# The rows of x and of the memory made on TensorE from their transposed parts instead of loaded

**Profile.** How to read it: one execution, slowest core, us unless ns; L and a number is a source line. 1 busy time by engine, 2 the same in 40 slices (tenths; PEclk the granted TensorE clock), 3 DMA queues, 4 the chain that set the end, 5 groups by cost and what they waited for, 6 DMA issues and landing times.

```text
span 350.6 us, 4540 instructions; the slowest of 8 cores (343.4 to 350.6 us)
## 1 busy us (share of the span) xinstructions
PE 306.8 (87%) x1900; PEld 189.1 (54%) x1900; DVE 86.4 (25%) x142; ACT 96.7 (28%) x157; POOL 12.7 (4%) x25
## 2 busy tenths in 40 slices
PE   2989968999999788799999997999996999967572
PEld 2858634786567456457774795766523666411110
DVE  2360414433530652570003433000203000000004
ACT  4240443523610652442115732211021112100000
POOL 3001000000030000004000000000000000000000
PEclk9989999999999996899999998999996999999997
DMA  7999999999999993799995999999999999999990
GB/s 178 271 337 348 298 360 334 345 299 329 340 342 355 306 327 115 264 312 339 341 357 212 311 300 338 350 338 353 335 353 346 343 338 301 346 343 348 344 375 30
DMA packets 16403, 109.60 MB, mean 313 GB/s; under 512 B 1888, under 2 KB 2144, under 8 KB 3712
## 3 DMA queue, kind: packets, MB, share of 16 engines
q1 hardware_dynamic: 15840, 107.49, 90.8%
q0 software_dynamic: 544, 1.82, 1.9%
HBM read 109.03 MB, written 0.28 MB: 312 GB/s over the span
## 4 chain that ended last, share of the span: by engine, by line
PE 57%; DMA 28%; ACT 5%; DVE 4%; issue 4%; SPq 1%; DVEq 0%; ACTq 0%
DMA raw<-stream 28%; PE acc L1026 18%; PE part L978 10%; PE acc L1009 5%; ACT w_hi L556 3%; PE part L997 3%; PE part L906 3%; PE part L907 3%; PE part L908 3%; PE turn L1070 2%; PE acc L1017 2%; PE part L987 2%; DVE w_lo L714 1%; PE turn L1050 1%; PE turn L906 1%
## 5 line engine op out<-in xcount | busy, mean ns | idle before, releaser
L1026 PE MATMUL acc<-raw,xo_raw 128*64 128x256 f32 x384 | 45.9, 384 | 4.2 <-DMA raw<-stream 4.2
L997 PE MATMUL part<-raw,h 128*64 128x512 f32 x128 | 30.5, 602 | 11.6 <-DMA raw<-stream 11.5
L1026 PEld LDWEIGHTS acc<-raw,xo_raw 128*64 128x64 f32 x384 | 25.8, 137 | 20.7 <-DMA raw<-stream 5.7
L714 DVE TENSOR_TENSOR w_lo<-raw,w_hi 128x2048 fp32r<-128x2048 f32 x11 | 25.2, 2292 | 24.9 <-ACT w_hi L556 24.8
L1026 PE MATMUL acc<-raw,x 128*64 128x256 f32 x256 | 31.3, 400 | 0.0
L997 PEld LDWEIGHTS part<-raw,h 128*64 128x64 f32 x128 | 8.0, 136 | 32.7 <-DMA raw<-stream 22.7
L1026 PEld LDWEIGHTS acc<-raw,x 128*64 128x64 f32 x256 | 18.5, 144 | 10.6 <-issue 3.2
L556 ACT ACTIVATE w_hi<-raw 128x2048 fp32r<-128x2048 f32 x11 | 21.0, 1905 | 7.7 <-PE acc L1009 7.0
L774 DVE SCALAR_TENSOR_TENSOR rows<-rows,part 128x512 f32<-128x512 f32 x2 | 1.4, 686 | 86.7 <-PE part L997 86.7
L978 PE MATMUL part<-xT_hi,w_hi 128*128 128x512 f32 x48 | 13.3, 434 | 1.4 <-ACT w_hi L556 1.4
L572 ACT ACTIVATE stage<-acc 128x256 f32<-128x256 f32 x20 | 7.6, 382 | 24.1 <-PE acc L1026 24.1
(11 more groups left out here) (165 smaller groups left out, 422.8 us busy)
## 6 DMA issues: line engine op xcount, KB each, us to landing
raw<-stream SPq DMA_DIRECT2D x99, 1024.0 KB, 20.6
raw<-stream SPq DMA_DIRECT2D x4, 512.0 KB, 18.6
raw<-stream SPq DMA_DIRECT2D x4, 256.0 KB, 5.0
band<-bias_rows POOLq DMA_DIRECT2D x2, 512.0 KB, 11.5
tables<-table POOLq DMA_DIRECT2D x1, 376.5 KB, 11.7
xo_raw<-xo SPq DMA_DIRECT2D x1, 264.0 KB, 16.7
rows<-x_rows POOLq DMA_DIRECT2D x1, 256.0 KB, 8.0
out<-rows SPq DMA_DIRECT2D x2, 128.0 KB, 1.7
```

Of the source, the lines that this page charges most:

```text
L714: dve.tensor_tensor(lo, raw[SLOT[c]][:], hi.bitcast(F32), ALU.subtract).then_inc(lo_ready, 1)
L997: mm = pe.matmul(dst[half_rows(j), :], lhs[:, 2 * half + k, :], tile(w, 2 * k + j), start=half == 0 and k == 0, stop=half == n - 1 and k == 1)
L1026: mm = pe.matmul(a[half_rows(j), 0:NH], lhs, w[:, k * NB + j * NH:k * NB + (j + 1) * NH], start=start, stop=stop)
```

**Starting point.**

| | us |
|---|---|
| median of 3 runs | 356.34 (355.31 to 356.68) |
| the profiled execution: time | 352.67 |
| the profiled execution: span of the slowest core | 350.6 |
| spans of the 8 cores | 343.4 to 350.6 |
| TensorE (PE) busy | 306.8 (87%) |
| weight loads (PEld) busy | 189.1 (54%) |
| ScalarE (ACT) busy | 96.7 (28%) |
| VectorE (DVE) busy | 86.4 (25%) |
| DMA, the stream's queue | 107.49 MB, 90.8% |
| share of the chain that ended last: PE, DMA | 57%, 28% |

**Task.**

```python
def token_mix(x, mem, ...):
    proj = x @ w_in                      # (512, 1024) @ (1024, 10240)
    c_h, c_b, c_c, dq, dk, dv, mq, gl = jnp.split(proj, IN_SPLITS, axis=-1)
    y = depthwise_conv3(c_c * c_h, conv_w)
    out_a = (c_b * y) @ w_conv_out
    # 8 heads, two score maps each, shared relative-position bias
    p = softmax(q1 k1 + bias) - lam * softmax(q2 k2 + bias)
    out_b = (rms_norm(p @ v, subln_g) * (1 - lam_init)) @ w_diff_out
    # 4 heads over the 256 rows of memory
    mk, mv = jnp.split(mem @ w_mem_kv, 2, axis=-1)
    out_c = (softmax(mqh @ mk) @ mv) @ w_mem_out
    ga, gb, gc = jnp.split(sigmoid(gl + b_gate), 3, axis=-1)
    return (ga * out_a + gb * out_b + gc * out_c) @ w_o

x = layer_norm(ALPHA * x + token_mix(...), ln1_g, ln1_b)
x = layer_norm(ALPHA * x + square(relu(x @ w_mlp1)) @ w_mlp2, ln2_g, ln2_b)
```

**Patch.** The row forms of x and of the memory are no longer in the stream: three chunks (xr twice, mr once) and their splits go. In their place 12 jobs stand in ORDER, `xr 0` to `xr 7` around the two chunks of ch1, and `mr 0` to `mr 3` behind the first chunk of dv0. A job multiplies 128 by 128 blocks of the high and of the low part of the transposed form with an identity matrix in fp32r, adding the two in a bank of `turn`: 8 products for 128 rows by 512 columns. ScalarE takes the high part from the bank, VectorE the low part, as the splits did. The transposed x stays in its place until the last of these jobs; the row form of x, the transposed memory, z, ym and px change places, and so do the buffers that join the stream there. The first two now join after `xr 7`, where it was the last job of scores.

```diff
--- before.py
+++ after.py
@@ -72,10 +72,10 @@
 chunk gl4 1; stage gl4; scores 6; diag 5; exp 6
 chunk gl5 0; fold gl4; scores 7; diag 6; exp 7; turn_p 4; turn_p 5; split ch1 0
 chunk cc1 0; diag 7; turn_p 6
-chunk gl5 1; stage gl5; turn_p 7; split xr 0
-chunk cc1 1; stage cc1; split ch1 1; split xr 1
-chunk ch1 0
-chunk ch1 1; stage ch1; fold gl5
+chunk gl5 1; stage gl5; turn_p 7
+chunk cc1 1; stage cc1; split ch1 1
+chunk ch1 0; xr 0; xr 1; xr 2; xr 3
+chunk ch1 1; stage ch1; xr 4; xr 5; fold gl5; xr 6; xr 7
 chunk cb1 0; mix_x 0; conv_turn 1; mix_x 1
 chunk cb1 1; stage cb1; mix_x 2; mix_x 3
 chunk out0_0 0; mix_x 4; fold cb1; mix_x 5
@@ -83,8 +83,8 @@
 chunk mk0 0; z_stage 0 0; fold out0_0
 chunk mk0 1; z_stage 0 1; z_fold 0 0
 chunk mk1 0; z_stage 1 0; z_fold 0 1
-chunk mk1 1; z_stage 1 1; z_fold 1 0; split mr 0
-chunk dv0 0; z_fold 1 1
+chunk mk1 1; z_stage 1 1; z_fold 1 0
+chunk dv0 0; z_fold 1 1; mr 0; mr 1; mr 2; mr 3
 chunk dv0 1; stage dv0; m_scores 0
 chunk dv1 0; m_scores 1
 chunk dv1 1; stage dv1; att_turn 0; m_turn 0; m_turn 1
@@ -147,7 +147,7 @@
     return [tuple(int(w) if w.isdigit() else w for w in step.split()) for step in steps if step.strip()]
 
 
-SPECIAL = ("xT", "xr", "mT", "mr")
+SPECIAL = ("xT", "mT")
 SCHEDULE = read_schedule(ORDER)
 
 SPLITS = [("xT", 0), ("dk0", 0)] + [s[1:] for s in SCHEDULE if s[0] == "split"]
@@ -162,7 +162,7 @@
 HI_NO = {s: i for i, s in enumerate(HI_ORDER)}
 
 
-JOIN_AFTER = [("scores", HEADS - 1)] * 2 + [("chunk",) + HI_ORDER[-1]] * 2 + [("chunk", "dv1", 1)] * 2 + [
+JOIN_AFTER = [("xr", 7)] * 2 + [("chunk",) + HI_ORDER[-1]] * 2 + [("chunk", "dv1", 1)] * 2 + [
     ("m_scores", 1)] * 3 + [("chunk", "mv1", 1)]
 MORE = len(JOIN_AFTER)
 
@@ -212,7 +212,7 @@
 ACC_NO = {b: i for i, b in enumerate(ACC_BLOCKS)}
 
 TURN_KINDS = ("bias", "fold", "scores", "conv_turn", "turn_p", "att_turn", "z_fold", "m_scores", "m_turn", "norm1",
-              "turn_x1", "norm2", "ln")
+              "turn_x1", "norm2", "ln", "xr", "mr")
 TURN_JOBS = [s for s in SCHEDULE if s[0] in TURN_KINDS]
 TURN_NO = {s: i for i, s in enumerate(TURN_JOBS)}
 FOLDED = {s[1] for s in SCHEDULE if s[0] == "fold"}
@@ -238,20 +238,20 @@
 
         xT_hi = at("xT_hi", 0, [P, KT, S], F32R)
         xT_lo = at("xT_lo", 16, [P, KT, S], F32R)
-        xr_hi = at("xr_hi", 0, [P, S // P, D], F32R)
-        xr_lo = at("xr_lo", 16, [P, S // P, D], F32R)
-        mT_hi = at("mT_hi", 0, [P, KT, M], F32R)
-        mT_lo = at("mT_lo", 8, [P, KT, M], F32R)
-        z_hi = at("z_hi", 16, [P, KT, MEM_HEADS * T], F32R)
-        z_lo = at("z_lo", 24, [P, KT, MEM_HEADS * T], F32R)
-        ym = at("ym", 16, [P, KT, MEM_HEADS, T], F32)
+        px = at("px", 0, [P, KT, HEADS, T], F32)
 
         kT_hi = at("kT_hi", 32, [P, 4, S], F32R)
         kT_lo = at("kT_lo", 40, [P, 4, S], F32R)
-        px = at("px", 32, [P, KT, HEADS, T], F32)
         q_hi = at("q_hi", 48, [P, HEADS, 2 * T], F32R)
         q_lo = at("q_lo", 52, [P, HEADS, 2 * T], F32R)
         band = at("band", 56, [P, 4, S], F32)
+        xr_hi = at("xr_hi", 32, [P, S // P, D], F32R)
+        xr_lo = at("xr_lo", 48, [P, S // P, D], F32R)
+        mT_hi = at("mT_hi", 32, [P, KT, M], F32R)
+        mT_lo = at("mT_lo", 40, [P, KT, M], F32R)
+        z_hi = at("z_hi", 48, [P, KT, MEM_HEADS * T], F32R)
+        z_lo = at("z_lo", 56, [P, KT, MEM_HEADS * T], F32R)
+        ym = at("ym", 48, [P, KT, MEM_HEADS, T], F32)
 
         pT_hi = at("pT_hi", 64, [P, S // P, HEADS * T], F32R)
         pT_lo = at("pT_lo", 72, [P, S // P, HEADS * T], F32R)
@@ -263,7 +263,7 @@
         h = at("h", 72, [P, DFF // P, T], F32)
 
         w_hi = [at(f"w_hi{i}", 80 + 8 * i, [P, CHUNK], F32R) for i in range(HI)]
-        homes = [96 + 8 * s for s in range(RAW)] + [48, 56, 80, 88, 32, 40, 0, 8, 24, 16]
+        homes = [96 + 8 * s for s in range(RAW)] + [16, 24, 80, 88, 0, 8, 32, 40, 56, 48]
         raw = [at(f"raw{i}", kb, [P, CHUNK], F32) for i, kb in enumerate(homes)]
         w_lo = [at(f"w_lo{i}", kb, [P, CHUNK], F32R) for i, kb in enumerate(homes)]
 
@@ -299,6 +299,7 @@
         tables = at("tables", R + 42.8125, [P, TABLE], F32)
         small = at("small", R + 45.875, [P, 132], F32)
         fold_lam = at("fold_lam", R + 46.4375, [P, T], F32)
+        ident_r = at("ident_r", R + 46.6875, [P, P], F32R)
 
         ident, fold, pair, lam_in, gate_bias, taps, subln = (tables[:, PLACE[n]] for n in TABLES)
         pair = pair.rearrange("p (a b) -> p a b", b=P)
@@ -355,7 +356,7 @@
         squared, ss_ready, att_std_ready, r_ready = (
             sem(n) for n in ("squared", "ss_ready", "att_std_ready", "r_ready"))
         m_max_ready, m_exp_done, m_diag_ready = (sem(n) for n in ("m_max_ready", "m_exp_done", "m_diag_ready"))
-        ln_loaded = sem("ln_loaded")
+        ln_loaded, ident_ready = sem("ln_loaded"), sem("ident_ready")
         rows_loaded, res_step, stats_ready = sem("rows_loaded"), sem("res_step"), sem("stats_ready")
         var_ready, std_ready, ln_rstd = sem("var_ready"), sem("std_ready"), sem("ln_rstd")
         centred, x1_ready, h_ready = sem("centred"), sem("x1_ready"), sem("h_ready")
@@ -410,7 +411,7 @@
 
         def special(name, half, t):
 
-            n = {"xT": KH, "xr": 2, "mT": KT, "mr": 2}[name]
+            n = {"xT": KH, "mT": KT}[name]
             return t[:, n * half:n * half + n, :].rearrange("p a b -> p (a b)")
 
         first_hi = [special("xT", 0, xT_hi), w_hi[0]]
@@ -424,7 +425,7 @@
 
         kT_no = {s: i for i, s in enumerate(s for s in SCHEDULE if s[0] == "kT")}
         mix_no = {s: i for i, s in enumerate(s for s in SCHEDULE if s[0][:3] == "mix")}
-        hi_lo_turns = [s for s in TURN_JOBS if s[0] in ("turn_p", "z_fold", "m_turn") or s[0] == "fold" and s[1][:2] == "dq"]
+        hi_lo_turns = [s for s in TURN_JOBS if s[0] in ("turn_p", "z_fold", "m_turn", "xr", "mr") or s[0] == "fold" and s[1][:2] == "dq"]
         hi_lo_no = {s: i for i, s in enumerate(hi_lo_turns)}
         gl_no = {s[1]: i for i, s in enumerate(s for s in SCHEDULE if s[0] == "fold" and s[1][:2] == "gl")}
         z_folds = [s for s in TURN_JOBS if s[0] == "z_fold"]
@@ -537,15 +538,13 @@
         @block.scalar
         def _(act):
             def special_hi(name, half):
-                return special(name, half, {"xT": xT_hi, "xr": xr_hi, "mT": mT_hi, "mr": mr_hi}[name])
+                return special(name, half, {"xT": xT_hi, "mT": mT_hi}[name])
 
             def split_hi(name, half):
                 c = CHUNK_NO[name, half]
                 wait_loaded(act, c)
                 if name in SPECIAL:
-                    if name == "xr":
-                        wait_block(act, "dk1")
-                    if name in ("mT", "mr"):
+                    if name == "mT":
                         act.wait_ge(part_done, mix_no["mix_x", 7] + 1)
                     dest = special_hi(name, half)
                 else:
@@ -601,6 +600,8 @@
                 if kind == "split":
                     split_hi(s[1], s[2])
                 elif kind == "xo":
+                    act.wait_ge(small_loaded, 16 * 2)
+                    act.activation(ident_r[:], ident, ACT.Copy).then_inc(ident_ready, 1)
                     act.wait_ge(xo_loaded, 16)
                     act.activation(x66_hi[:], xo_raw[:], ACT.Copy).then_inc(xo_hi_ready, 1)
                 elif s == ("chunk", "dv0", 0):
@@ -626,6 +627,16 @@
                         act.wait_ge(ss_ready, n + 1)
                         act.activation(att_std[:, 2 * n:2 * n + 2], att_ss[:, 2 * n:2 * n + 2], ACT.Sqrt,
                                        scale=1.0 / (2 * DK), bias=eps_col).then_inc(att_std_ready, 1)
+                elif kind in ("xr", "mr"):
+                    i = s[1]
+                    wait_turn(act, s)
+                    if kind == "xr":
+                        wait_turned(act, ("scores", HEADS - 2))
+                        wait_turned(act, ("scores", HEADS - 1))
+                    else:
+                        act.wait_ge(part_done, mix_no["mix_x", 7] + 1)
+                    dest = (xr_hi if kind == "xr" else mr_hi)[:, i // 2, i % 2 * NB:(i % 2 + 1) * NB]
+                    act.activation(dest, bank(s)[:], ACT.Copy).then_inc(turn_hi, 1)
                 elif kind == "band":
                     act.wait_ge(band_loaded, 16 * (s[1] + 1))
                     act.activation(band[half_rows(1)], band[half_rows(0)], ACT.Copy).then_inc(band_ready, 1)
@@ -707,8 +718,8 @@
                 c = CHUNK_NO[name, half]
                 dve.wait_ge(hi_ready, split_count(name, half))
                 if name in SPECIAL:
-                    hi = special(name, half, {"xT": xT_hi, "xr": xr_hi, "mT": mT_hi, "mr": mr_hi}[name])
-                    lo = special(name, half, {"xT": xT_lo, "xr": xr_lo, "mT": mT_lo, "mr": mr_lo}[name])
+                    hi = special(name, half, {"xT": xT_hi, "mT": mT_hi}[name])
+                    lo = special(name, half, {"xT": xT_lo, "mT": mT_lo}[name])
                 else:
```

(27 more changed lines are left out.)

**Predicted.** TensorE was taken to bound the kernel where the change acts, the stream later. TensorE 14 to 15 us later, less some 3 us of slack, nothing back for bytes, leaves about 11 us: 366.5 us, range 359 to 373.

**Effect.** Change in run time: +2.9%.

The changed kernel is slower: ratio 1.0291, 95% interval 1.0248 to 1.0335, some 10 us (undisturbed executions took 364.9 to 366.7 us; before 354.7 to 356.7). Executions in which the cores of one die ran at a lower clock than the others are left out of the ratio; with them the median of the changed kernel is 381.74 us against 355.82 us.

The account below looks back on a forecast made before the run.

Parts of the forecast that it names:

- TensorE comes late, and the stream's buffers come free late: At the dv chunk ending at 210.6 us, TensorE finishes 14 to 15 us later; transfers behind wait for buffers it frees.
- the two banks must also be emptied, which I take to cost little more, since they overlap: In the added jobs, emptying both banks by ScalarE and VectorE was claimed to cost little beyond the products; no size given.
- 1.2 us for a job: In the added jobs for x and the memory, eight products take about 1.2 us, twelve jobs 14 us.
- The three missing transfers give nothing back: In the stream behind the late dv chunk, dropping three 1 MB chunks, 9.1 us of transfer, gains nothing.
- Some 3 us of slack: At the dv chunk ending at 210.6 us, transfers before the change had some 3 us of slack against TensorE.
- The strongest way to the other side: Products overlap, buffers suffice: 9.1 us of bytes come off, last 65 us absorb TensorE's lag; about 350 us, faster 0.07.

**Why the prediction was right in its time, and where its terms were off.**

The forecast was 366.5 us, slower; measured is 1.0291 times the 356 us of before, 366 us.

**The main cause, as forecast: TensorE comes late, and the stream's buffers come free late.** The added jobs stand in stretches where TensorE has next to no idle time. At the end of the last dv chunk it is 18.0 us late (medians of the eight cores, counted from the same job upstream: 82.6 us against 64.5 us). With the same short stream and the same buffers, but with the jobs all but taken out, the kernel took 354.36 us (one execution), where the kernel before took 352.7 to 357.9 us. With the jobs alone added to the kernel before, it took 1.0551 times as long. So the work makes the slowness; the places of the tensors don't, and letting the first two buffers join later in the kernel before cost 1.2 us (ratio 1.0035).

**The step that failed: "the two banks must also be emptied, which I take to cost little more, since they overlap".** They do overlap, but the emptying is the longer side. A full bank takes 0.61 us on ScalarE and then 0.70 us on VectorE, one after the other, while eight products take 0.89 us at full clock (one starts every 0.111 us). A new job can go into a bank only when it is empty again, and on the chain one bank's round of filling and emptying is 2.52 us. With two banks a job costs half of that, 1.26 us, and the stretch with the four jobs of the memory grew by 5.1 us. The lateness was forecast as 14 to 15 us from the products alone (1.2 us for a job), with nothing for the emptying. The 96 products at 0.111 us are only 10.7 us. So the 1.2 us for a job was nearly right by luck: its products were priced too high and the emptying at nothing. How little depends on the products shows in the kernel with one product in a job instead of eight: 13.9 us of the 18.0 us were still there. Some 3 us of these 13.9 us are clock (the twelve products of a ch chunk took 4.00 us where 2.78 us is full speed, a dv chunk 3.48 us for 1.90 us); the other 11 us are twelve jobs at 0.96 us, half of a round of 1.91 us.
The Trainium skill, TensorEngine Tiling (Array Packing), section PSUM Bottleneck, says that tiling speeds up TensorE but not the emptying of PSUM, which may become the bottleneck. No tiling was run here, but the trace shows the same order: with an eighth of the products a bank still took 0.61 and 0.70 us to empty.

**A term that wasn't in the sum: the clock.** The waits for banks leave TensorE idle for moments (0.93 us before the third job of x on core 2), and on seven of eight cores its granted clock was below full speed somewhere between 150 and 166 us. On core 2 it was 0.69 from 158 to 166 us, as a mean over parts at 1.2 and at 2.4 GHz, where it had been 1.00 before. There a product started every 0.21 us instead of every 0.11 us, and the twelve products of 512 columns beside them took 4.62 us. On core 4, whose clock stayed at 1.00, the same twelve took 2.78 us, and the stretch with the jobs of x took 50.10 us against 53.59 us on core 2. From the same job upstream to the end of the last dv chunk, core 4 was 13.9 us later than before (79.1 against 65.2 us) and core 2 was 17.4 us later (82.6 against 65.2 us). So up to 3.5 us of the 18.0 us are clock. The Trainium skill, TensorE: Matmul & The Clock Gate, Part 1, describes this gate as one that throttles when idle and is released by activity; that fits rows in which the clock falls after the waits and is full again in the dense stretch behind (1.00 from 166 us on). That the waits brought it down is my reading and was not tested: core 4 waited as much (TensorE busy for 6.77 of 8.00 us from 150 to 158 us) and kept its clock.

**"The three missing transfers give nothing back": nearly so, and perhaps too low by 2 to 4 us.** With three unread chunks back in the changed kernel, the ratio to before was 1.0392 instead of 1.0291 (3.6 us, give or take 3.7), and the stretch behind the dv chunks took 136.27 us instead of 134.15 us. Of the 9.1 us that the bytes take at full rate, that is a quarter to two fifths, and it is not clear of nothing; a full worth of some 9 us is ruled out.

**"Some 3 us of slack": about 4, as a remainder.** Slack is how far the stream could let TensorE fall behind before the end moved. From the end of the last dv chunk to the end, the kernel before needs 140.35 us and the changed one 134.15 us. If 2.1 us of these 6.2 us are the bytes, the other 4.1 us are slack of the stream against TensorE, which the lateness used up first; no run measured the slack by itself. That it is used up is seen in three kernels: 134.15 us with the change, 134.73 us with one product in a job, and 133.31 us with the jobs added to the old stream, though the last was 10 us later still and had 3 MB more. Once TensorE is late enough, the rest is a fixed stretch of stream.

**So the sum:** 18.0 us late, less the 6.2 us that came back behind the dv chunks (slack and bytes), is 11.8 us by the medians of the profiled cores; forecast was 14 to 15 less 3, some 11. The clock made the first term larger by 3 to 4 us, what came back was about 3 us more than the slack forecast, and the two errors nearly cancelled. The direction and the path were forecast rightly; that the time came out within 1 us is luck in good part. The medians of the cores' spans rose by 13.0 us in these two executions, 1.6 us of that already there before the first added job; the timed executions rose by 10 us.

**The strongest way to the other side, the bytes coming off and the lateness taken up in TensorE's waits of the last 65 us,** did not happen, since the stream waits for the buffers that TensorE frees. On core 2 the DMA share is 0.20 from 158 to 166 us and 0.32 from 200 to 210 us, where the kernel before had 0.99 and 1.00.

**What stays open.** How much of the lateness a third bank, or emptying by one engine alone, would take away wasn't tried. In the profiled execution of the changed kernel, cores 6 and 7 had a granted clock of 0.81 from 300 us on and ended with TensorE as the limit: 364.9 us on core 6, against 362.5 us on the slowest of the others. The Trainium skill, TensorE: Matmul & The Clock Gate, Part 1, tells of a limit at 13/16 of the clock for a whole die once a third core of it runs dense products. 0.81 is that ratio, but cores 4 and 5 of the same die had 1.00 from 300 to 340 us, so it did not take the whole die here. Nothing was run to test it, and it explains 2 us of one execution at most. How much the bytes are worth between nothing and 7 us, and how the extra lateness of the kernel with both splits and jobs parts into splits and clock, stays open too.

**What to carry to other kernels.**

Before making data on TensorE instead of loading it, ask whether the stream is last where the loads stood, and whether TensorE has time where the work goes. Here it was the other way round, and 3 MB were worth 2.1 or 3.6 us by two measures, with 9 us ruled out. Price a job by its bank's round, filling plus emptying, and not by its products alone: with two banks in turn a job cost half a round, 1.26 and 0.96 us here. And ask what an engine's lateness does to the buffers that it frees. To see which side is last, measure from one fixed job to another: a stretch that stays at 133 to 135 us, in three kernels whose TensorE came 13.9, 18.0 and 28.4 us late to it, is bound by the stream.

**What the runs showed that was not expected.**

- Products of 128 columns in fp32r start every 0.111 us at full clock, with a weight load for each (0.19 us long, overlapped); the forecast had 0.147 us from transposes of the same size.
- One 512-column product in the place of eight small ones saved 4.1 us of lateness over twelve jobs, where by their starts alone (0.89 us against 0.23 us in a job) it would be 7.9 us: about half of the product time was hidden already, as one bank is filled while the other is emptied.
- A split of a loaded chunk (1.91 us on ScalarE, then 2.29 us on VectorE) does not stand on the chain of the kernel before where it is that of the memory's rows. With bank-emptying jobs behind it in the same order it was on the chain in full. It is part of the 9 us by which the kernel with splits and jobs was slower than the one with the jobs in place of the splits; a lower clock is another part.
- The granted clock fell in a stretch with only short waits for a bank: on core 2 it was 0.69 over 8 us in which TensorE was busy for 7.48 of 8.00 us. On core 4, with 6.77 and then 7.36 of 8.00 us busy, it stayed at 1.00.
